# Router logits from plain transposed rows, with the norm's scale applied to the logits, one softmax, and top-k rounds shared by prompt and sample

## The diff under test

The rows are transposed as they are after the residual add, before the norm, and the two halves of a row separately. The gain (norm weight times modulation scale) is multiplied into two copies of the router weights (WRM) before the output projection, the shift's share of the logits (BIAS) comes from a matmul of its own, and the norm's reciprocal is applied to the 16 logits of a token. The transposes and logits of all but the last half tile stand in the middle of the output projection's tiles. The normalised rows that the expert loop gathers are written by ScalarE, those of the last tile in the second block. The softmax is one exponential over all three tiles and ends in the first block, ahead of which only chunk 10's matmuls remain on TensorE; that chunk's copy moves to the second block. In the top-8 rounds the prompt's 16 rows lie on partitions 32 to 47 beside the sample's on 0 to 15 (its unused columns filled with -1), so that four rounds serve both where there were six; the scan and the mask are likewise one.

The diff, cut to its core (semaphores, bank numbers and index changes are left out):

```diff
+        vc_at = cursor[0]
         VC = part(6 * HD).rearrange("p (h d) -> p h d", h=6)
+        WRM = part(2 * KT * NE, vc_at).rearrange("p (i k e) -> p i k e", i=2, k=KT)
+        BIAS = part(2 * NE, vc_at + 2 * KT * NE).rearrange("p (i e) -> p i e", i=2)
+        BIAS_ROWS = part(NE, vc_at + 2 * (KT + 1) * NE)
+        LGT = part(TT * NE, vc_at + (2 * KT + 3) * NE).rearrange("p (t e) -> p t e", t=TT)
...
+        AT_PLACE = {1: 0, 0: 1, 2: 2}
...
+        def normalise(t):
+
+            nc.scalar.wait_ge(S["n2_rs"], t + 1)
+            nc.scalar.activation(XN[:, t, :], X[:, t, :], ACT.Identity, scale=RS[:, t:t + 1]).then_inc(S["n2_xn"], 1)
...
-                    def transposed(t):
-
-                        pe.wait_ge(S["n2_xn"], t + 1)
-                        for j in range(2):
...
-                    def logits(t):
-
-                        for j in range(2):
-                            copied(pe, f"y{t}_{j}")
+                    def transposed(t, j):
+
...
+                        ps = open_tile(pe, f"y{t}_{j}")
+                        for k in range(4):
+                            ins = nc.tensor.transpose(ps[:, k * P:(k + 1) * P], X[:, t, (4 * j + k) * P:(4 * j + k + 1) * P], ident)
+                        close_tile(ins, f"y{t}_{j}")
+
...
+                        ps = open_tile(pe, f"rt{t}") if j == 0 else psum[:, T.at[f"rt{t}"][0], :]
+                        pe.wait_ge(S["wrm_ready"], 2)
+                        copied(pe, f"y{t}_{j}")
+                        for k in range(4 * j, 4 * j + 4):
+                            ins = nc.tensor.matmul(ps[:, 0:NE], HT[:, k, t * P:(t + 1) * P], WRM[:, min(t, 1), k, :],
+                                                   start=(k == 0), stop=(k == KT - 1))
+                        if j == 1:
+                            close_tile(ins, f"rt{t}")
+
...
                         for k in range(KT):
-                            ins = nc.tensor.matmul(ps_rt[:, t * NE:(t + 1) * NE], HT[:, k, t * P:(t + 1) * P], WR[:, k, :],
-                                                   start=(k == 0), stop=(k == KT - 1))
...
+                            ins = nc.tensor.matmul(ps[0:2, 0:NE], MOD[:, 3 * KT + k, :], WR[:, k, :], start=(k == 0), stop=(k == KT - 1))
+                        close_tile(ins, "rb")
...
+                    def router_bias_spread():
...
+                        for i in range(2):
+                            ins = nc.tensor.matmul(ps[:, i * NE:(i + 1) * NE], esum[0:2, i, :], BIAS_ROWS[0:2, :], start=True, stop=True)
...
+                    between = {(0, 0): [router_bias],
+                               (0, 1): [router_bias_spread, lambda: transposed(0, 0)],
+                               (1, 0): [lambda: transposed(0, 1)],
+                               (1, 1): [lambda: transposed(1, 0), lambda: logits(0, 0), lambda: logits(0, 1)],
+                               (2, 0): [lambda: transposed(1, 1)],
+                               (2, 1): [lambda: transposed(2, 0), lambda: logits(1, 0), lambda: logits(1, 1)]}
                     for t in range(TT):
                         for half in range(2):
-                            if (t, half) == (TT - 1, 1):
-                                transposed(0)
                             ps = open_tile(pe, f"wo{t}_{half}")
                             for k in range(KT):
+                                if k == KT // 2:
+                                    for work in between[t, half]:
...
-                    transposed(1)
-                    ps_rt = open_tile(pe, "rt")
-                    pe.wait_ge(S["wr_in"], 16)
-                    logits(0)
-                    transposed(2)
-                    logits(1)
-                    close_tile(logits(2), "rt")
+                    logits(2, 0)
+                    transposed(2, 1)
+                    logits(2, 1)
                     ada_main(pe, l, 10)
...
+                    def transposed_copy(t):
+
+                        copy_out(f"y{t}_0", HT[:, 0:4, t * P:(t + 1) * P], lambda ps: ps.rearrange("p (k t) -> p k t", k=4))
...
+                    for t in range(TT - 1):
+                        transposed_copy(t)
+                        if t:
+                            normalise(t - 1)
                         act.wait_ge(S["x_mixed"], 2 * t + 2)
                         nc.scalar.activation(XN[:, t, :], X[:, t, :], ACT.Square, accum_out=SS[:, t:t + 1]).then_inc(S["n2_sq"], 1)
-                        act.wait_ge(S["n2_ms"], t + 1)
-                        nc.scalar.activation(SD[:, t:t + 1], MS[:, t:t + 1], ACT.Sqrt).then_inc(S["n2_sd"], 1)
-
-                    def modulated(t):
-
-                        ps = take(act, f"y{t}_0")
-                        for k in range(4):
-                            ins = modulate_act(HT[:, k, t * P:(t + 1) * P], ps[:, k * P:(k + 1) * P], 1, 3, k, min(t, 1))
...
-                    square_root(0)
-                    square_root(1)
-                    modulated(0)
-                    square_root(2)
-                    modulated(1)
-                    modulated(2)
+                        square_root(t)
+                    transposed_copy(TT - 1)
+                    normalise(TT - 2)
+                    for half in range(2):
+                        cols = slice(half * CH, (half + 1) * CH)
+                        act.wait_ge(S["x_mixed"], 2 * TT - 1 + half)
+                        nc.scalar.activation(XN[:, TT - 1, cols], X[:, TT - 1, cols], ACT.Square,
+                                             accum_out=SS[:, TT - 1 + half:TT + half]).then_inc(S["n2_sq"], 1)
+                    square_root(TT - 1)
 
...
-                    ps = take(act, "rt")
                     act.wait_ge(S["router_max"], 1)
-                    for t in range(TT):
-                        ins = nc.scalar.activation(AFF[:, t, :], ps[:, t * NE:(t + 1) * NE], ACT.Exp, bias=RMX[:, t:t + 1],
-                                                   accum_out=RSM[:, t:t + 1])
-                    release(ins, "rt")
-                    copy_out("ada10", adas(10), lambda ps: ps)
+                    nc.scalar.activation(AFF, LGT, ACT.Exp).then_inc(S["router_exp"], 1)
...
                     def second_norm(t):
-                        dve.wait_ge(S["n2_sq"], t + 1)
-                        nc.vector.tensor_scalar(MS[:, t:t + 1], SS[:, t:t + 1], 1.0 / D, EPS, ALU.mult, ALU.add).then_inc(S["n2_ms"], 1)
+
                         dve.wait_ge(S["n2_sd"], t + 1)
                         nc.vector.reciprocal(RS[:, t:t + 1], SD[:, t:t + 1]).then_inc(S["n2_rs"], 1)
+
+                    def transposed_copy(t):
+
+                        ps = take(dve, f"y{t}_1")
+                        release(nc.vector.tensor_copy(HT[:, 4:8, t * P:(t + 1) * P], ps.rearrange("p (k t) -> p k t", k=4)), f"y{t}_1")
+
+                    def logits(t):
+
+                        ps = take(dve, f"rt{t}")
                         dve.wait_ge(S["n2_rs"], t + 1)
-                        nc.vector.tensor_scalar(XN[:, t, :], X[:, t, :], RS[:, t:t + 1], None, ALU.mult).then_inc(S["n2_xn"], 1)
...
-                        ps = take(dve, f"y{t}_1")
-                        for k in range(4):
-                            ins = modulate_dve(HT[:, 4 + k, t * P:(t + 1) * P], ps[:, k * P:(k + 1) * P], 1, 3, 4 + k, min(t, 1))
...
+                        ins = nc.vector.scalar_tensor_tensor(LGT[:, AT_PLACE[t], :], ps[:, 0:NE], RS[:, t:t + 1], BIAS[:, min(t, 1), :], ALU.mult,
+                                                             ALU.add)
...
+                    for i in range(2):
+                        nc.vector.tensor_tensor(WRM[:, i], WR[:, :, :], SC[:, 1, :, i].unsqueeze(2).broadcast_to((P, KT, NE)),
+                                                ALU.mult).then_inc(S["wrm_ready"], 1)
...
-                        if i in (2, 4):
-                            second_norm(i // 2 - 1)
-                        if i == 4:
-                            dve.wait_ge(S["sc_ready"], 4)
-                            for c in (6, 7):
-                                copied(dve, f"md{c}")
-                            modulated(0)
+                        if i == 0:
+                            ps = take(dve, "rb")
+                            release(nc.vector.tensor_copy(BIAS_ROWS[0:2, :], ps[0:2, 0:NE]), "rb")
+                        elif i in (1, 3):
+                            dve.wait_ge(S["n2_sq"], t + 1)
+                            nc.vector.tensor_scalar(MS[:, t:t + 1], SS[:, t:t + 1], 1.0 / D, EPS, ALU.mult, ALU.add).then_inc(S["n2_ms"], 1)
+                            second_norm(t)
+                            if i == 1:
+                                ps = take(dve, "rbb")
+                                release(nc.vector.tensor_copy(BIAS, ps[:, 0:2 * NE].rearrange("p (i e) -> p i e", i=2)), "rbb")
+                                copied(dve, "rbb")
+                            transposed_copy(t)
+                            if i == 3:
```

(136 more changed lines are left out.)

15 lines of the change are left out of this document (4 added, 11 removed).

## The computation

```python
xs = xs + g1 * mix                                   # mix ends in: merged @ w_out
xs = xs + g2 * expert_choice_ffn(rms_norm(xs, norm2_g[l]) * (1 + sc2) + sh2, *ffn_w)

def expert_choice_ffn(h, w_router, w_gate, w_up, w_down):
    B, L, D = h.shape
    cap = EC_CAPACITY * L // N_EXPERTS
    aff = jax.nn.softmax((h @ w_router).astype(jnp.float32), axis=-1)
    g, idx = lax.top_k(jnp.swapaxes(aff, 1, 2), cap)
    xs = jax.vmap(lambda hb, ib: hb[ib])(h, idx)
    a = jnp.einsum('becd,edf->becf', xs, w_gate)
    u = jnp.einsum('becd,edf->becf', xs, w_up)
    y = jnp.einsum('becf,efd->becd', jax.nn.silu(a) * u, w_down) * g[..., None].astype(h.dtype)
    return jax.vmap(lambda ib, yb: jnp.zeros((L, D), yb.dtype).at[ib.reshape(-1)].add(yb.reshape(-1, D)))(idx, y)
```

## The kernel as it stood

| | |
|---|---|
| time, median of 3 (range) | 1758.37 us (1757.31 to 1761.59) |
| the profiled execution's own time | 1759.09 us |
| its span | 1757.3 us |
| TensorE (PE) busy | 1572.3 us, 89% |
| VectorE (DVE) busy | 535.8 us, 30% |
| ScalarE (ACT) busy | 483.0 us, 27% |
| GpSimd (POOL) busy | 326.9 us, 19% |
| moved by DMA | 536.33 MB, mean 305 GB/s |

### Profiler output for the unedited kernel

The page is one execution under the profiler, slowest core; times in us unless marked ns, Lnnn a source line. Parts: engine busy times, 40 slices in busy tenths (PEclk is TensorE's granted clock), DMA queues, the critical chain, the costliest instruction groups (busy, mean ns, idle before and its releaser), DMA issues. The chain is left out here.

```text
span 1757.3 us, 20905 instructions
## 1 busy us (share of the span) xinstructions
PE 1572.3 (89%) x8165; PEld 939.2 (53%) x8165; DVE 535.8 (30%) x904; ACT 483.0 (27%) x900; POOL 326.9 (19%) x184
## 2 busy tenths in 40 slices
PE   5999999998989889788879999999989898988984
PEld 3998898854324233242259888996543332422431
DVE  3633444332121121031238244443311211212113
ACT  3335554222112121021143455431221210211211
POOL 1554456400000000000035545462000000000000
PEclk8999999998999999999989999999899999999998
DMA  9624344537999999999974434355489999999994
GB/s 370 223 96 153 144 144 150 227 161 310 416 429 429 428 428 429 430 428 426 425 279 162 146 119 148 139 192 239 157 353 429 428 427 429 428 430 429 429 427 172
DMA packets 48618, 536.33 MB, mean 305 GB/s; under 512 B 13200, under 2 KB 13608, under 8 KB 16808
## 3 DMA queue, kind: packets, MB, share of 16 engines
q1 hardware_dynamic: 48552, 535.43, 74.6%
HBM read 533.05 MB, written 2.36 MB: 305 GB/s over the span
## 5 line engine op out<-in xcount | busy, mean ns | idle before, releaser
L1541 PE MATMUL psum<-ring,arena 128*64 128x512 f32 x2048 | 462.0, 599 | 52.1 <-DMA ring<-in_w_e_gu 52.0
L807 PE MATMUL psum<-HTH,WSR 128*128 128x384 f32 x1536 | 412.8, 342 | 6.4 <-ACT arena L564 3.7
L1541 PEld LDWEIGHTS psum<-ring,arena 128*64 128x64 f32 x2048 | 140.8, 137 | 346.3 <-issue 248.6
L807 PEld LDWEIGHTS psum<-HTH,WSR 128*128 128x128 f32 x1536 | 280.6, 188 | 19.8 <-issue 14.6
L746 POOL TENSOR_TENSOR WSR<-ring,WSR 128x1024 fp32r<-128x1024 f32 x96 | 233.9, 2437 | 261.0 <-ACT WSR L1041 261.0
L807 PE MATMUL psum<-HTL,WSR 128*128 128x384 f32 x768 | 259.5, 338 | 0.0
L1702 DVE TENSOR_TENSOR arena<-arena,psum 64x512 f32<-64x512 f32 x64 | 44.2, 690 | 507.3 <-ACT arena L1621 507.3
L1041 ACT ACTIVATE WSR<-ring 128x1024 fp32r<-128x1024 f32 x96 | 101.6, 1059 | 288.1 <-PE psum L807 288.1
L1571 PE MATMUL psum<-ring,arena 128*64 128x512 f32 x768 | 171.8, 596 | 0.0
L807 PEld LDWEIGHTS psum<-HTL,WSR 128*128 128x128 f32 x768 | 144.7, 188 | 1.0 <-issue 1.0
L1621 ACT ACTIVATE arena<-psum 64x512 f32<-64x512 f32 x64 | 37.6, 588 | 360.0 <-PE psum L1541 359.3
(11 more groups left out here) (190 smaller groups left out, 1491.7 us busy)
## 6 DMA issues: line engine op xcount, KB each, us to landing
ring<-in_w_e_gu SPq DMA_DIRECT2D x128, 2048.0 KB, 20.4
ring<-in_w_e_down SPq DMA_DIRECT2D x48, 2048.0 KB, 21.0
ring<-in_w_ada SPq DMA_DIRECT2D x24, 2048.0 KB, 8.9
ring<-in_w_in SPq DMA_DIRECT2D x24, 2048.0 KB, 7.8
arena<-in_w_e_down SPq DMA_DIRECT2D x16, 2048.0 KB, 24.3
ring<-in_w_branch SPq DMA_DIRECT2D x4, 2048.0 KB, 7.7
ring<-in_w_out SPq DMA_DIRECT2D x4, 2048.0 KB, 7.7
GROW<-in_b_ada SPq DMA_DIRECT2D x8, 512.0 KB, 8.5
```

Source lines behind the costliest of these rows:

```text
L807: ins = nc.tensor.matmul(ps[:, 0:TOK], WSR[:, w, i % 2, k, :], x[:, k, :], start=(k == 0 and w == 0 and x is HTH), stop=(k == KT - 1 and w ...
L1541: ins = nc.tensor.matmul(pb[half][64 * m:64 * m + 64, :], XE[:, k, j, :], w[:, 2 * (k % 2) + m, half * CH:(half + 1) * CH], start=(k == 0) ...
```

## On the chip

The edit hardly moved the run time (-0.49%).

The changed kernel takes 1748.82 us (median of 20 runs, 1745.7 to 1757.47), the kernel before 1758.27 us (median of 20, 1754.46 to 1763.38). The ratio is 0.9951, 95% interval 0.9941 to 0.9960: about 9 us, half a per cent. The profiled execution of the changed kernel was the fastest of its 20 (1745.7 us, span 1743.6 us), and it had reached the point ahead of the output projection 3.0 us earlier than the profile of before, in work that the change doesn't touch.

A forecast was written before the change was run, and what follows sets the result against it. Expert loop bound by DMA, so the first reload's time counts: 6.5 + 17 + 7.7 = 31.2 us against 35.7, 4.4 us per layer, 8.8 us for two. Predicted 1749.5 us, 8 times in 10 between 1743 and 1756.

The forecast's parts named there:

- What sets the end: DMA-bound expert loop: its time is set by when the stream starts to run without a gap; some 10 us idle per layer.
- What the pieces cost ahead of the last tile: Before the last wo tile's end: twelve more transposes, two tiles' logits and small bias matmuls, together about 6.5 us.
- What remains behind the last tile: From the last wo tile to the gathers: 17 us instead of 27.9, naming about 4, 3.64 and about 1.5 us.
- The 7.7 us from the gathers to the reload: Stretch from the gathers to the expert loop's first reload, taken as unchanged at 7.7 us.
- Only some 0.8 us: Top-8 rounds, scan and mask lose about 2 us; only this part counts, because chunk 11's row matmuls hold up TensorE.
- The move as the source of the gain: Router work put ahead of the last wo tile's end shortens the chain to the first reload, 4.4 us per layer.
- The transfers as a second floor: DMA floor up to the first reload, the same as before: 6.5 us plus 25 us for five units, 31.5 us.
- The way to slower: Pieces inside the projection wait on copies, 6.5 becoming 13 us: about 2 us per layer, 1763 us; slower by over 0.3%: 0.06.

## Looking back

### Why the prediction was right in its time and wrong in its parts

The forecast was 1749.5 us; the kernel takes 1748.8 us, 9 us less than before. The main cause is that the first reload of the expert loop comes earlier, because TensorE's clock doesn't fall to 1.2 GHz in the routing and because the top-8 rounds are 2 us shorter. In the profiled executions the reload comes 5.7 and 6.3 us earlier in the two layers, counted from the issue of the two w_e_down units just ahead of the projection; in the first layer that is 6.1 us from the clock and 2.0 us from the rounds, less 2.35 us that the router's new form costs (by comparison with the old router that has its wait filled and the shared rounds). The new form pays by keeping the clock up, and not by shortening what stands behind the projection. With the old router, three useless matmuls that fill one wait brought the kernel before from 1758.2 to 1749.4 us, the shared rounds alone brought it from 1757.8 to 1751.4 us, and both together to 1743.6 us, 5 us below the changed kernel. And in the changed kernel with six rounds put back there was a layer in which the clock fell at chunk 10 in spite of the new form: its first reload came after 78.95 us, where it came after 79.07 us before.

**What sets the end: right.** The forecast said that idle DMA between the projection and the first reload is what the change can win. From the second layer's first reload to the end it is 471.1 us in the trace of before and 471.7 us in that of after.

**What the pieces cost ahead of the last tile, 6.5 us: too small.** It is 7.6 us: from the two w_e_down units until the projection's first slot is free it is 43.77 us before and 51.37 after. The sum left out that TensorE waits 1.15 us at 362.63 for a PSUM bank that VectorE frees late (it still holds the bias, behind the first tile's norm).

**What remains behind the last tile, 17 us up to the gathers: too large.** It is 15.4 us. The sum took chunk 10's matmuls at 3.64 us, as they stand in the trace of before, at a granted clock of 0.50; at 2.4 GHz they take 1.92 us. A duration was carried over from a stretch whose clock the change itself altered. The rounds, taken at 0.8 instead of 2.0 us (the next step), are another 1.2 us too many. The two make more than the 1.6 us, but the sum names only 9.1 of its 17 us as terms (4, 3.64 and 1.5), so which part was too small can't be told. The 7.7 us from the gathers to the reload, taken as before, are 6.6 us for a like reason: the stretch from the mask to the reload ran at 0.81 before and at 1.00 after.

**"Only some 0.8 us" of the shorter rounds count: the step that failed.** It rested on chunk 11's row matmuls ending 0.8 us before the mask in the first layer. That was so only where chunk 11 itself ran partly at the low clock (3.46 us; 1.92 us in the second layer). In the second layer of the same trace TensorE waited 2.45 us for the mask (L1661; L1498 are the positions' transposes):

```profile
1276.09 0.39 PE L1498 MATMUL psum<-C,arena 16*128 16x16 f32 x3 [2.45 <-DVE arena L1661]
```

In the changed kernel the way from the copied affinities to the mask is 2.0 us shorter, and the mask still ends behind chunk 11's rows (406.34 against 405.89 us), so that all of it counts. With the six rounds put back into the changed kernel its median rose by 4.5 us, 2.2 us per layer; part of that may be the clock.

**The move as the source of the gain: wrong.** The forecast let 10.9 us vanish behind the last tile at a price of 6.5 us. Of the 12.19 us that lay between the last tile and chunk 10, 3.3 us were the low clock (logits 6.98 us, and 3.64 us with the wait filled). In the first layer, at the same clock and with the same rounds, the old router needs 71.01 us from the w_e_down units to the first reload and the new one 73.36 us: the moved work saves 5.2 us behind the tile and costs 7.6 us ahead of it. That the time came out is luck in good part: the gain that the forecast gave to the move (4.4 us per layer) lies near what clock and rounds brought (79.07 - 71.01 = 8.1 us) less what the move cost (2.35 us).

**The transfers as a second floor, reached at nearly the same time: seen, but not what binds.** The forecast gave the transfers themselves 31.5 us (6.5 us and 25 us for five units) up to the reload. Counted in the same way the reload came after 7.6 + 15.4 + 6.6 = 29.6 us, ahead of that. In the changed kernel the DMA share is 1.00 or more from 399 us on, as forecast. Yet kernels whose reload came earlier or later went with the reload: with the six rounds put back 4.5 us slower, with the old router, filled wait and shared rounds 5.2 us faster. In both traces the first four reloads go out within 16.38 us, at TensorE's pace; that units still queued at the first reload are worked off in the slack of these is argued, not shown.

**The way to slower** (the pieces at the later logits' pace) didn't come about: two tiles' logits took 1.86 us each inside the projection, at a clock of 1.00.

The Trainium skill, in "TensorE: Matmul & The Clock Gate", section "What's actually happening", states that the array's clock is throttled by default and that activity releases the throttle. The trace agrees: 0.50 where matmuls of 16 columns stood around a wait of 1.53 us, 1.00 where the same wait was filled. The Trainium skill's section "HAM oscillation — how this bites in real kernels" on the same page advises, for a matmul loop with few rows that waits for its loads, to restructure the loop so that TensorE stays warm; here the wait was for VectorE's norm, and with the reordered work the profiled execution stayed at 1.00.

What stays open: that the wait as such made the clock fall isn't shown. With two tiles' logits put behind the projection it fell to 1.2 GHz while TensorE was busy without a wait, so the work around the wait may count as much as the wait; the filling changed both at once, as it took away the wait and put other matmuls between the logits. The clock also falls in some executions of the changed form. The changed kernel's one profiled execution took 1745.7 us, at the lower end of its 20 runs. Two variants are the same up to and through chunk 10, and there the clock at chunk 10 was 0.50 and 0.69 in the two layers with six rounds, and 0.50 in the second layer with two rounds fewer. The changed kernel's 20 runs spread over 12 us, and the two longest are among the three with the lowest mean clock (0.981). How much of its median is lost to that, and what filling would bring it, was not tried.

### What to carry to other kernels

Before a duration is carried from a profile into a sum, look at the granted clock of its stretch: a short chain of small matmuls may have been timed at half the clock (6.98 us here for what takes 3.64 at 2.4 GHz), and then filling the waits can be worth more than shortening the work. Moving work ahead of a stage that frees the load slots isn't free: here 7.6 us ahead of the last projection tile bought 5.2 us behind it. And when two engines run side by side towards one wait, see which ends last in every layer and at either clock before a saving on one of them is written off.

### What the runs showed of the hardware that wasn't expected

- A wait of 1.53 us between two groups of 16-column matmuls was followed by a granted clock of 0.52 over the next 8 us; with 2.5 us of filling matmuls in its place it was 1.00 over the 5 us in which the logits ran. The kernel gained about 9 us.
- A wait isn't needed for the fall: with three tiles' logits nearly back to back the clock was 0.93 over 4 us in which TensorE was busy throughout, and 0.59 over the next 7.7 us.
- A top-8 step over 256 columns took 0.42 us on 16 partitions and on 48, so the rows of a second problem on further partitions added no time to it.
